# Two tiles of the down weights and the last five chunks' second up weights converted to 16 bits in DRAM during the merge

### What does this kernel compute?

```python
# D_MODEL 2048, SEQ 2048, D_FF 5632, CONV_WIDTH 3; parallel retention and block-sparse attention come before
    x = x + merged @ w_out[l]                  # merged: gated sum of the two attention branches
    h2 = rmsnorm(x, ffn_norm_w[l])
    up = causal_dwconv(h2 @ w_ffn_up[l], conv_w[l], conv_b[l])
    a, b = jnp.split(up, 2, axis=-1)
    x = x + (jax.nn.silu(a) * b) @ w_ffn_down[l]
    return rmsnorm(x, final_norm_w)
```

### What does the change do?

22 new transfers from DRAM to DRAM are issued by GpSimd during the merge, about one every second weight column: they write 16-bit copies of `d_wd0` and `d_wd1` (`scr_wd16`, 6 pieces each) and of the ten up weight tiles of the last five chunks (`scr_up16`). The loads of `fring` for the second visits (p = 1) of these chunks read `scr_up16`. The two down weight tiles are loaded from `scr_wd16` by SyncE, in one transfer each, instead of twelve converting transfers of GpSimd. In the down stage SyncE asks for the first four residual tiles before it waits for the stores to `scr_gt`, not after.

```diff
@@ -248,6 +248,9 @@
     k.xb_in = [one(f"xb_in{i}", 16) for i in range(3)]
     k.x2_out = [one(f"x2_out{i}", 16) for i in range(3)]
     k.gt_out = [one(f"gt_out{i}", 16) for i in range(2)]
+    k.wd16_in = [one(f"wd16_in{i}", 16) for i in range(2)]
+    k.wd16_out = [one(f"wd16_out{i}", 16) for i in range(2)]
+    k.up16_out = one("up16_out", 16)
     k.wd_in = [one(f"wd_in{i}", 16) for i in range(6)]
     k.gtt_in = [one(f"gtt_in{i}", 16) for i in range(5)]
     k.xr_in = [one(f"xr_in{i}", 16) for i in range(4)]
@@ -869,7 +872,7 @@
     for n, (half, t, q) in enumerate(DOWN):
         w, m = wd_slot(half, q), half * NT + t
         if t == 0:
-            pe.wait_ge(*k.wd_in[w].at(half, q))
+            pe.wait_ge(*(k.wd16_in[q].at("all") if half == 0 and q < 2 else k.wd_in[w].at(half, q)))
         if n in (2, 3):
             pe.wait_ge(*k.dve_out.at("f_c11", NU - 4 + n))
         elif n in (4, 6):
@@ -1691,12 +1694,32 @@
 
 
 def pool_fring(pool, k, v):
+    c, ps = VISITS[v]
     for i, ab in enumerate("ab"):
         slot = f_ring(v, ab)
         if v >= 3:
             pool.wait_ge(*k.psum_full.at("used", v - 3))
+        src = k.dram["w_upt"][2 * c + i]
+        if ps == (1,):
+            if c == NFF - NTAIL and i == 0:
+                pool.wait_ge(*k.up16_out.at("all"))
+            src = k.up16[2 * (c - NFF + NTAIL) + i]
         pool.dma_start(out=k.tile[f"fring{slot}"][:].rearrange("p c n -> p (c n)"),
-                       in_=k.dram["w_upt"][2 * VISITS[v][0] + i]).then_inc(*k.fw_in[slot].mark("f" + ab, v))
+                       in_=src).then_inc(*k.fw_in[slot].mark("f" + ab, v))
+
+
+TURNED = [("wd", q, kc) for q in (0, 1) for kc in range(0, NH, 4)] + [("up", i) for i in range(2 * NTAIL)]
+
+
+def pool_turned(pool, k, key):
+
+    if key[0] == "wd":
+        _, q, kc = key
+        cols = slice(kc * 512, min(kc + 4, NH) * 512)
+        pool.dma_start(out=k.wd16[q][:, cols], in_=k.dram["w_dnt"][q][:, cols]).then_inc(*k.wd16_out[q].mark("all"))
+    else:
+        i = key[1]
+        pool.dma_start(out=k.up16[i], in_=k.dram["w_upt"][2 * (NFF - NTAIL) + i]).then_inc(*k.up16_out.mark("all"))
 
 
 def pool_wd(pool, k, half, q, lo, hi):
@@ -1731,6 +1754,8 @@
     pool_col(pool, k, ("up", 0))
     for i, key in enumerate(COLS[FIRST_MERGE + 5:]):
         pool_col(pool, k, key)
+        for turned in TURNED[len(TURNED) * i // 43:len(TURNED) * (i + 1) // 43]:
+            pool_turned(pool, k, turned)
         if i % 3 == 2 and i // 3 < 8:
             pool_wout(pool, k, i // 12, i // 3 % 4, i // 3 % 4 + 1)
 
@@ -1741,13 +1766,8 @@
     for v in range(3):
         pool_fring(pool, k, v)
     pool.wait_ge(*k.psum_full.at("end", "out"))
-    half = VISITS.index((NFF - 1, (0,)))
     for v in range(3, len(VISITS)):
         pool_fring(pool, k, v)
-        if v - 3 == half:
-            pool_wd(pool, k, 0, 0, 0, NH)
-        elif v - 3 == half + 1:
-            pool_wd(pool, k, 0, 1, 0, NH)
 
     pool.wait_ge(*k.psum_full.at("end", "ffn_up"))
     pool_wd(pool, k, 0, 2, 0, NH)
@@ -1986,15 +2006,24 @@
                 sp.wait_ge(*k.gt_out[i].at(UNIT_AT[NH - 1, i]))
             for t in (1, 2, 3):
                 sp_gtt(sp, k, t)
+        if n == UNIT_AT[NFF - 1, 0] + 1:
+            sp.wait_ge(*k.psum_full.at("p3", UNIT_AT[NFF - 1, 0]))
+            sp_wd(sp, k, 0)
         if n == UNIT_AT[NFF - 1, 0] + 2:
-            sp.wait_ge(*k.psum_full.at("p3", UNIT_AT[NFF - 1, 0]))
             sp_gtt(sp, k, 0)
+            sp_wd(sp, k, 1)
         sp.wait_ge(*k.dve_out.at("f_g", n))
         sp.dma_start(out=k.gt[8 * p:8 * p + 8, :, c * 128:(c + 1) * 128].rearrange("t p n -> p t n"),
                      in_=T[f"f_g{n % 2}"][:, :].rearrange("p (t n) -> p t n", n=128)).then_inc(*k.gt_out[n % 2].mark(n))
         k.gt_out[n % 2].also("all")
 
 
+def sp_wd(sp, k, q):
+    sp.wait_ge(*k.wd16_out[q].at("all"))
+    sp.dma_start(out=k.tile[f"d_wd{wd_slot(0, q)}"][:].rearrange("p c n -> p (c n)"), in_=k.wd16[q]).then_inc(
+        *k.wd16_in[q].mark("all"))
+
+
 def sp_gtt(sp, k, m):
     half, t = m // NT, m % NT
     sp.dma_start(out=k.tile[f"d_gtt{m % 5}"][:], in_=k.gt[t][:, half * NH * 128:(half + 1) * NH * 128]).then_inc(
@@ -2005,8 +2034,6 @@
     T, d = k.tile, k.dram
     sp.wait_ge(*k.act_out.at("end", "ffn_up"))
     sp.wait_ge(*k.dve_out.at("end", "ffn_up"))
-    sp.wait_ge(*k.gt_out[0].at("all"))
-    sp.wait_ge(*k.gt_out[1].at("all"))
 
     def load_xr(m):
         src = k.x2 if m < NT else k.x3
@@ -2024,6 +2051,8 @@
         sp.wait_ge(*k.x2_out[s].at("all"))
     for m in range(4):
         load_xr(m)
+    for i in range(2):
+        sp.wait_ge(*k.gt_out[i].at("all"))
     sp_gtt(sp, k, 4)
     sp_const(sp, k, (("e_wbc", d["final_norm_w"].partition_broadcast(128)),), "final")
     for m in range(2 * NT):
@@ -2093,6 +2122,8 @@
     k.mg = scratch("scr_mg", [NT, 128, KC * 128], BF16)
     k.x2 = scratch("scr_x2", [S, D], F32)
     k.gt = scratch("scr_gt", [NT, 128, NFF * 128], BF16)
+    k.wd16 = scratch("scr_wd16", [2, 128, NH * 512], BF16)
+    k.up16 = scratch("scr_up16", [2 * NTAIL, 128, KC * 128], F16)
     k.x3 = scratch("scr_x3", [S, D], F32)
     with ExitStack() as stack:
         k.ps = [stack.enter_context(nc.psum_tensor(f"ps{i}", [128, 512], F32)) for i in range(8)]
```

### What did one profiled run look like?

The page is one execution under the profiler, slowest core; times in us unless marked ns, Lnnn a source line. Parts: engine busy times, 40 slices in busy tenths (PEclk is TensorE's granted clock), DMA queues, the critical chain, the costliest instruction groups (busy, mean ns, idle before and its releaser), DMA issues.

```text
span 3870.7 us, 54076 instructions; the slowest of 8 cores (3842.2 to 3870.7 us)
## 1 busy us (share of the span) xinstructions
PE 3598.6 (93%) x17984; PEld 1690.5 (44%) x17984; DVE 1786.6 (46%) x3545; ACT 1161.2 (30%) x2025; POOL 157.7 (4%) x302
## 2 busy tenths in 40 slices
PE   4689988799996999999699999999999997999998
PEld 2335544344442444444244444444444443444444
DVE  2326767434562121111133677777777783111222
ACT  4325655123223111111023444444444441000111
POOL 0000000000000000000000000000000010010000
PEclk9899999999997999999899999999999999999999
DMA  6247777523326333222654233333333368868442
GB/s 178 81 90 126 125 123 134 91 42 47 56 42 109 68 67 68 51 56 47 143 192 175 57 66 66 66 66 66 76 78 66 66 110 164 234 174 203 157 153 89
DMA packets 417577, 393.67 MB, mean 102 GB/s; under 512 B 345376, under 2 KB 361888, under 8 KB 402208
## 3 DMA queue, kind: packets, MB, share of 16 engines
q1 hardware_dynamic: 374400, 252.84, 25.1%
q0 software_dynamic: 42912, 137.38, 21.3%
HBM read 385.44 MB, written 93.85 MB: 124 GB/s over the span
## 4 chain that ended last, share of the span: by engine, by line
PE 83%; DMA 8%; DVE 4%; issue 2%; SPq 1%; ACT 1%; DVEq 0%; ACTq 0%; POOLq 0%
PE ps L761 26%; PE ps L360 26%; PE ps L884 15%; PE ps L368 6%; PE ps L712 5%; DMA p_xt<-x 2%; DMA m_pt<-m_p 2%; DVE m_s L1317 1%; DMA o_mgt<-scr_mg 1%; PE ps L524 1%; PE ps L491 1%; DMA fring<-w_upt 1%; DMA scr_gt<-f_g 1%; SPq L1922 1%; DMA g_orA<-scr_or 0%
## 5 line engine op out<-in xcount | busy, mean ns | idle before, releaser
L360 PE MATMUL ps<-hT,wt 128*128 128x512 bf16 x3712 | 846.1, 383 | 4.8 <-DVE r_rt L1214 2.6
L884 PE MATMUL ps<-d_wd,d_gtt 128*128 128x512 bf16 x2816 | 610.5, 380 | 6.7 <-DVE e_xr L1651 6.7
L360 PEld LDWEIGHTS ps<-hT,wt 128*128 128x128 bf16 x3712 | 362.2, 99 | 424.6 <-issue 18.1
L884 PEld LDWEIGHTS ps<-d_wd,d_gtt 128*128 128x128 bf16 x2816 | 276.1, 98 | 341.0 <-issue 10.2
L368 PE MATMUL ps<-wv,hT 128*128 128x512 bf16 x1536 | 365.3, 390 | 0.0
L761 PE MATMUL ps<-h,fring 128*128 128x512 f16 x1376 | 327.5, 381 | 13.0 <-DMA fring<-w_upt 11.6
L761 PE MATMUL ps<-h,f_t 128*128 128x512 f16 x1376 | 326.8, 380 | 1.0 <-ACT f_u L1103 1.0
L1472 DVE TENSOR_TENSOR g_sg<-ps,g_sg 128x512 f32<-128x512 f32 x128 | 82.5, 686 | 511.8 <-PE ps L360 510.5
L761 PE MATMUL ps<-h_s,f_t 128*128 128x512 f16 x1376 | 311.0, 379 | 0.4 <-DVE h L1512 0.4
L1651 DVE TENSOR_TENSOR e_xr<-ps,e_xr 128x512 f32<-128x512 f32 x128 | 87.9, 690 | 444.0 <-PE ps L884 402.1
L712 PE MATMUL ps<-o_wout,o_mgt 128*128 128x512 bf16 x1024 | 227.9, 384 | 35.0 <-DMA o_mgt<-scr_mg 35.0
(11 more groups left out here) (147 smaller groups left out, 3556.5 us busy)
## 6 DMA issues: line engine op xcount, KB each, us to landing
fring<-w_upt POOLq DMA_DIRECT2D x98, 512.0 KB, 7.3
wt<-w_cols POOLq DMA_DIRECT2D x71, 512.0 KB, 7.2
e_xr<-scr_x SPq DMA_DIRECT2D x32, 1024.0 KB, 6.9
scr_gt<-f_g SPq DMA_DIRECT2D x88, 256.0 KB, 2.6
d_gtt<-scr_gt SPq DMA_DIRECT2D x32, 704.0 KB, 8.6
p_xt<-x SPq DMA_DIRECT2D x16, 1024.0 KB, 9.8
o_xb<-x SPq DMA_DIRECT2D x16, 1024.0 KB, 6.6
scr_x<-o_xb SPq DMA_DIRECT2D x16, 1024.0 KB, 4.7
```

Source lines behind the costliest of these rows:

```text
L360: mm = pe.matmul(k.ps[bank][:, :], wt[:, w0 + kc, :], acts[:, kc, j * 512:(j + 1) * 512], start=(kc == 0), stop=(kc == last))
L884: mm = pe.matmul(k.ps[DOWN_BANKS[n % 8]][:, :], gt[:, kc * 128:(kc + 1) * 128], T[f"d_wd{w}"][:, kc, :], start=(kc == 0), stop=(kc == NH - 1))
```

### How fast was the old version?

| quantity | before |
|---|---|
| time, median of 3 runs | 3872.07 us (3870.15 to 3875.64) |
| time of the profiled execution | 3871.7 us |
| its span, slowest core (3) | 3870.7 us; the cores lie between 3842.2 and 3870.7 us |
| TensorE (PE) busy | 3598.6 us, 93% of the span |
| waits of PE for `fring` (up weights), whole span | 11.6 us, 2 times |
| waits of PE in the down stage for the additions into `e_xr` | 6.7 us, once |
| loads of `fring`, median from issue to landing, whole span | 7.3 us (98 loads, 512 KB written each) |
| loads of `wt` (merge and projection weights), the same | 7.2 us (71 loads, 512 KB) |

### Did it help?

Run time stayed within half a per cent, down by 0.48%.

The kernel after the change takes 3856 us (3851.5 to 3856.8), against 3872.7 us (3870.2 to 3875.7) before: a ratio of 0.9952, 95% interval 0.9936 to 0.9968. The two medians differ by 16.7 us. Numbers leave out what ran at a lower granted clock on the cores of one die: whole runs, such as one of the kernel after that took 4234.5 us, and cores 4 to 7 in the trace with the residuals in ScalarE's queue (0.92 against 0.97).

A forecast was written before the change was run, and what follows sets the result against it. The prediction took TensorE to bound the kernel nearly everywhere, but DMA to hold it back in the stretch changed. From 3872 us it took 20 and 3 us, giving 3849; it stated 3848 us, range 3839 to 3862.

The forecast's parts named there:

- The term for this stretch: End of the up stage, 3194.19 to 3243.40 us: both waits for up weights vanish, 20 of 21.5 us lost regained.
- The step on the down stage: Start of the down stage: residuals asked for sooner give back 3 of the 9 us PE loses there.
- the prediction's second reason: Start of the down stage: eleven megabytes of the other two down tiles still compete, so only 3 of 9 us return.
- The cost in the merge: Merge: 22 transfers of about 7 us each, hidden by four to five weight tiles in advance; cost 0 to 1 us.
- The rival: Merge: slow DRAM-to-DRAM conversions hold back weights, 1.5 us for each of 22, ending at 3882 us; chance of slower 0.05.

### Why was the prediction right, and where it was off?

What was forecast: that the two waits for up weights at the end of the up stage vanish, with the slow clock behind them, for 20 us; that the down stage gives back 3 of the 9 us lost there; that the 22 copies in the merge cost nothing; 3848 us in all (its own sum gives 3849). Measured were 3856 us.

**The main cause of the gain is that the last units of the up stage no longer wait for DMA.** Before, twelve converting pieces of down weights, 25 to 31 us from issue to landing (medians of the two sizes), stood in the stretch in which each 12 us unit needs its two 512 KB up weight tiles, and the four up weight tiles asked for beside them landed after 27.2 us (median). After, the down tiles land in 13.3 us whole and the four up weight tiles beside them in 12.5, no unit waits for them, and the up stage takes 1071.4 us on the mean of the cores in place of 1089.2: 17.8 us, against 16.7 us in the measured times. With the down tiles alone in 16 bits it took 1076.6 us, with the up weights alone 1079.5. Both halves are needed to be rid of all of it, and they overlap by 4.5 us. With the down tiles alone in 16 bits, but loaded through the same software queue as before in place of SyncE's, the stage took 1075.7 us and PE waited for up weights on no core: the gain is the DMA engines' time saved, not the queue.

The packets show what saves that time. A converting packet that writes 4 KB, and so reads 8, took 322 ns (median, kernel before, 3150 to 3235 us). A plain packet of 4 KB took 159 ns (the up weights' 16-bit copies, kernel after), a plain one of 8 KB 309 ns (the residuals, where ScalarE issues them), and one of 22 KB, the down tiles' 16-bit copies, 836 ns. The time goes by the bytes read; the conversion by itself adds 4% (322 against 309), and larger packets move no more per ns. It is the halved read that pays.

**The term for this stretch, 20 us, was too large through a count.** The prediction took 128 matmuls at 0.217 us for the stretch of 49.2 us on the slowest core, so that 21.5 us were lost; the timeline has 17 groups of eight, 136. These take 29.4 us, and a wait of 1.0 us for ScalarE at the end belongs to the kernel in both traces. The stretch after the change lasts 30.5 us, so 18.7 us could be had on the slowest core before; its whole up stage fell by 18.0 (1090.0 to 1072.0), and the mean over the cores is 17.8. The step that failed is the size of the loss, not the mechanism.

**The step on the down stage held in its mechanism and was mis-sized: 3 us forecast, 0.9 us measured** (625.0 to 624.1 us, mean of the cores, which differ among themselves by 7.6). With the old order of the requests put back the stage took 625.2 us, and in the three variants that changed the weights and kept the old order 623.8, 624.4 and 624.2. So no gain from asking sooner is shown. The residual loads were asked for before the end of the last store to the gated scratch, as forecast, in the same queue as that store, and they landed after 37.7 us each in place of 11.9: the wait only moved from the request to the transfer. The 1024 packets of 256 bytes of this store (64 for each DMA engine) are spread from 12.6 to 36.3 us after the first down matmul, about one for each packet of the converting loads in the software queue (940 in the same time, most of 4 KB), so that 256 KB take 28.7 us; a store with nothing beside it landed in 2.6. Nothing of that depends on when the loads behind it are asked for. With the four loads issued by ScalarE, which has a queue of its own, they landed after 15.7 us, PE had no wait and no slow clock, and the down stage fell to 618.0 us on the four cores compared (0 to 3), 6.6 us less than with the change. On core 3 that is 9.3 us less than before (627.3), the 9 us that the prediction had found lost there. So the prediction's second reason, that eleven megabytes of conversion compete, was no cause by itself: they competed there too. What cost PE time here was that they slowed the small packets at the head of the queue.

The Trainium skill, on the page "DMA: Bandwidth & Descriptors", section "Queues, rings and completion order", says that SyncE and ScalarE each own one ring on each of the same 16 DMA engines, and that an engine takes turns between the rings, packet by packet. The trace agrees: the residuals have queue number q10 when ScalarE issues them and q1 from SyncE, and the store's packets (q1) lie between those of q0, 1022 against 940 in 23.7 us.

**The cost in the merge was forecast as 0 to 1 us and is 0**: the merge took 629.3 us on the mean of the cores, 629.9 before. The copies took 10 to 13 us to land, not 7, and slowed the merge weights from 7.2 to 10.3 us, but each merge tile is worth 64 matmuls, 13.8 us at 0.216 us each, and four to five tiles lie ahead. The rival, conversions in DRAM that hold PE back, did not come about: they were slower than loads, by less than twofold.

What the forecast had no term for is the part ahead of the merge. There the programs differ only in one copy, issued 18 to 21 us ahead of the merge's first matmul. The length of this part moved by 4.3 us between the two traces (1242.4 to 1246.7, mean of the cores), and it lay between 1235.3 and 1250.3 in those of the variants with all eight cores compared. It offsets part of the 17.8 + 0.9 us found in the two changed stages; within such a scatter it cannot be put down to the change, nor can the change be cleared of it.

### What carries over to other kernels?

Where a converting load makes the tail of a stage late, look for a stage with idle DMA ahead of it, convert there into DRAM, and load half the bytes where time is short. Before asking for a load sooner, look at what stands ahead of it in the same queue: here, behind a store of small packets, the sooner request brought nothing that could be measured, and another engine's queue took the wait away. And where two halves of a change feed one backlog, measure each alone; their gains need not add up (here 12.6 and 9.7 us alone, 17.8 together).

### What did the runs show of the hardware that was not expected?

The wait for the first additions depends on the core's neighbour. Cores 0 and 1, 2 and 3, 4 and 5, 6 and 7 reach the down stage some microseconds apart, each counted from its own first instruction. In each of the four pairs, in the kernel before, the kernel after and the four variants with the residuals in SyncE's queue, 24 pairs in all, the core that came second had the longer wait. In the kernel after:

```
pair     first: start of down, wait     second: start, wait (us)
0, 1     core 1: 3212.5, 2.63           core 0: 3223.2, 7.27
2, 3     core 3: 3212.2, 2.54           core 2: 3223.6, 6.96
4, 5     core 5: 3216.1, 2.81           core 4: 3226.2, 6.22
6, 7     core 6: 3221.7, 2.49           core 7: 3230.0, 5.79
```

The packets point to a cause: between 5 and 10 us into the down stage a 4 KB packet of the converting loads takes 327 to 331 ns (mean) on the cores that come first, whose neighbour has not begun its own, and 410 to 420 ns on those that come second. And the first core's packets keep that speed only until 7 to 9 us after its neighbour's start, whether that comes 8.3 or 11.4 us after its own; from then on they take 345 ns and more. The Trainium skill's "HBM Reference", section "Specifications (TRN2)", says that two cores form a pair and share the bandwidth of one memory domain, which fits; no run here took one of the two away, so it is argued and not shown. In the kernel before and in the kernel after, the slowest core, which sets the time, is one that comes second and so has the longer of the two waits. With the residuals in a queue of their own the difference in the stage was gone: 617.8 to 618.0 us on all four cores compared.
